# Expert weights converted to bf16 in device memory ahead of the expert stages, with the projection stages reordered

## What was changed

Every expert's weights are copied memory to memory with a cast to bf16, into one row of 12288 elements per partition, by three DMAs per expert that GpSimd issues: four in each of the 16 convolution passes and the other 32 behind the convolution loop for layer 0; one in each of the 16 passes of the query projection and the other 80 behind the attention code for layer 1. Three semaphore keys go round, so a conversion waits for the third before it. An expert's slot is then filled by one bf16 copy on the sync engine, or for an overflow tile by one gather of GpSimd. In `mixer_out` the transposes of tile i-1 go ahead of the last projection group of tile i, its logits behind that group and ahead of tile i's layer norm; the logits are computed transposed (36 rows) and turned back two tiles later. The first expert's load is issued in tile 2 of `mixer_out` instead of before it.

```diff
+    wbf = [dtmp(f"wbf{i}", [NEXP * 128, 12288], BF16)[0] for i in range(2)]
+    B_wbf = [[Buf(f"wbf{i}_{e}") for e in range(NEXP)] for i in range(2)]
...
-        def post(i):
+        def turn(i):
...
+        def logits(i):
+            n = tiles[i][1]
             P, Bp = pl.get()
-            S.group(PE, [lambda e, kc=kc: e.matmul(P[0:n, 0:36], lhsT=hTf[:, kc, 0:n], rhs=wrt[:, kc, :], start=(kc == 0), stop=(kc == NJ - 1)) for kc in range(NJ)],
+            S.group(PE, [lambda e, kc=kc: e.matmul(P[0:36, 0:n], lhsT=wrt[:, kc, :], rhs=hTf[:, kc, 0:n], start=(kc == 0), stop=(kc == NJ - 1)) for kc in range(NJ)],
                     reads=[BhT, Bwr], writes=[Bp])
+            lt, Blt = lgt.get()
+            S.op(ACT, lambda e: e.copy(lt[:, 0:n], P[0:36, 0:n]), reads=[Bp], writes=[Blt])
+            lts[i] = (lt, Blt)
+
+        def logits_rows(i):
+            n = tiles[i][1]
+            lt, Blt = lts.pop(i)
+            P, Bp = pq.get()
+            S.op(PE, lambda e: e.transpose(P[0:n, 0:36], lt[:, 0:n], ident[0:36, 0:36]), reads=[Blt, B_cf], writes=[Bp])
...
             for q in range(4):
+                if q == 1 and i > 1:
+                    logits_rows(i - 2)
+                if q == 3 and i > 0:
+                    turn(i - 1)
...
+            if i > 0:
+                logits(i - 1)
             ln_rows(r, Br, n, g, b)
             hb, Bhb = hbt.get()
             S.op(ACT, lambda e: e.copy(hb[0:n, :], r[0:n, :]), reads=[Br], writes=[Bhb])
-            if i > 0:
-                post(i - 1)
             load(i + 2)
+            if i == 2:
+                X.load(1)
...
                 if kind == 'e':
-                    S.copy(POOL, dst, w2_d[l, e * 128:(e + 1) * 128, :], f'v{s}', writes=[Bc])
+                    S.copy(SP, t[:, :], wbf[l][e * 128:(e + 1) * 128, :], f'w{s}', reads=[B_wbf[l][e]], writes=[Bt])
                 else:
                     ix, Bix = self.idx
-                    S.gather(dst, w2_f, ix[:, 2, e:e + 1], 2 * NEXP * 128 - 1, f'v{s}', reads=[Bix], writes=[Bc])
+                    S.gather(t[:, :], wbf[l][:, :], ix[:, e:e + 1], NEXP * 128 - 1, f'wx{s}', reads=[Bix] + B_wbf[l], writes=[Bt])
+
+    todo = [[(e, c) for e in range(NEXP) for c in range(3)] for _ in range(2)]
+
+    def convert(l, n):
+
+        for _ in range(min(n, len(todo[l]))):
+            e, c = todo[l].pop(0)
+            if c < 2:
+                src = w13_d[l, e * 256:(e + 1) * 256, :].rearrange("(p a) m -> p a m", a=2)[:, c, :]
+            else:
+                src = w2_d[l, e * 128:(e + 1) * 128, :]
+            S.copy(POOL, wbf[l][e * 128:(e + 1) * 128, c * 4096:(c + 1) * 4096], src, f'cv{(e * 3 + c) % 3}', accw=[B_wbf[l][e]])
...
     for j in range(NJ):
         loadw(j + 1)
+        convert(0, 4)
...
     while pending:
         conv(*pending.pop(0))
 
+    convert(0, 3 * NEXP)
...
     for j in range(NJ):
         loadq(j + 1)
+        convert(1, 1)
...
         stage_V(k)
+    convert(1, 3 * NEXP)
```

More of the change, by code:

```diff
@@ L252, in build @@
     w2_d = din("w2", [2, NEXP * 128, 4096])
-    w13_f = w13_d.rearrange("l r m -> (l r) m")
-    w2_f = w2_d.rearrange("l r m -> (l r) m")
     wr_d = din("wr", [2, 128, NJ * 36])
@@ L370, in ln_rows, with mixer_out @@
              reads=[Brs, b[1]], writes=[Br])
-    def mixer_out(layer, tiles, lhs, lhsB, w, Bw, bsp, Bbsp, resid, resid_B, out_i):
-        g, b = load_gb(f'mix{layer}', XS2 + 4096)
+    def mixer_out(layer, tiles, lhs, lhsB, w, Bw, bsp, Bbsp, resid, resid_B, out_i, X):
         rts = Rot([M.put(f"rt{layer}_{i}", [128, D], XS2 + 20480 + i * 8192) for i in range(3)])
@@ L380, in mixer_out @@
         lgall, Blg = M.put(f"lgall{layer}", [128, len(tiles), 36], XS2 + 63744)
-        S.copy(SP, wrt[:].rearrange("p k m -> p (k m)"), wr_d[layer], 'wrt', writes=[Bwr])
-        S.op(DVE, lambda e: e.memset(lgall[:].rearrange("p t m -> p (t m)"), 0.0), writes=[Blg])
+        lgt = Rot([M.put(f"lgt{layer}_{i}", [36, 128], XS2 + 65184 + i * 512) for i in range(2)])
+        assert XS2 + 66208 <= BSP0
         pr = prot([0, 1, 2, 3])
-        pt = prot([4, 5, 6])
-        pl = prot([7])
+        pt = prot([4, 5])
+        pl = prot([6])
+        pq = prot([7])
         hr, Bhr = hres[out_i]
@@ L388, in mixer_out @@
         cur = {}
+        lts = {}
         def load(i):
@@ L413, in mixer_out @@
         load(1)
+        S.copy(SP, wrt[:].rearrange("p k m -> p (k m)"), wr_d[layer], 'wrt', writes=[Bwr])
+        g, b = load_gb(f'mix{layer}', XS2 + 4096)
+        S.op(DVE, lambda e: e.memset(lgall[:].rearrange("p t m -> p (t m)"), 0.0), writes=[Blg])
         for i, (c0, n) in enumerate(tiles):
@@ L425, in mixer_out @@
             S.op(ACT, lambda e: e.copy(hb[0:n, :], r[0:n, :]), reads=[Br], writes=[Bhb])
-            if i > 0:
-                post(i - 1)
             load(i + 2)
+            if i == 2:
+                X.load(1)
             S.copy(SP, hr[row0(layer, i):row0(layer, i) + n, :], r[0:n, :], f'hr{i % 3}', reads=[Br], accw=[Bhr])
             S.copy(SP, hw[row0(layer, i):row0(layer, i) + n, :], hb[0:n, :], f'hw{i % 2}', reads=[Bhb], accw=[Bhw])
-        post(len(tiles) - 1)
+        last = len(tiles) - 1
+        logits_rows(last - 1)
+        turn(last)
+        logits(last)
+        logits_rows(last)
         return lgall, Blg
@@ L451, in add_slot @@
             i = len(self.slots)
-            w13 = M.put(f"w13_{self.layer}_{i}", [128, NJ, 512], off, BF16)
-            w2 = M.put(f"w2_{self.layer}_{i}", [128, 2, D], off + 16384, BF16)
-            self.slots.append((w13, w2))
+            t, Bt = M.put(f"wex_{self.layer}_{i}", [128, 12288], off, BF16)
+            self.slots.append((t[:, 0:8192].rearrange("p (k m) -> p k m", k=NJ), t[:, 8192:12288].rearrange("p (f d) -> p f d", f=2), t, Bt))
         def load(self, upto):
@@ L460, in load @@
                 s = i % NSLOT
-                (a, Ba), (c, Bc) = self.slots[s]
+                t, Bt = self.slots[s][2:]
                 kind, e = self.order[i]
                 l = self.layer
[L464 to L473, removed]
                 if kind == 'e':
-                    S.copy(POOL, dst, w2_d[l, e * 128:(e + 1) * 128, :], f'v{s}', writes=[Bc])
+                    S.copy(SP, t[:, :], wbf[l][e * 128:(e + 1) * 128, :], f'w{s}', reads=[B_wbf[l][e]], writes=[Bt])
                 else:
                     ix, Bix = self.idx
-                    S.gather(dst, w2_f, ix[:, 2, e:e + 1], 2 * NEXP * 128 - 1, f'v{s}', reads=[Bix], writes=[Bc])
+                    S.gather(t[:, :], wbf[l][:, :], ix[:, e:e + 1], NEXP * 128 - 1, f'wx{s}', reads=[Bix] + B_wbf[l], writes=[Bt])
[8 more added lines that the diff above has]
+            S.copy(POOL, wbf[l][e * 128:(e + 1) * 128, c * 4096:(c + 1) * 4096], src, f'cv{(e * 3 + c) % 3}', accw=[B_wbf[l][e]])
     def route(layer, NT, lgall, B_lga, X, nprefetch):
@@ L498, in route @@
         idst, Bidst = wt("idst", [128, NTI], U32)
-        widx, Bwidx = wt("widx", [128, 3, nov], U32)
+        widx, Bwidx = wt("widx", [128, nov], U32)
         rec, Brec = wt("rec", [128, NT, 2, 4])
@@ L632, in route @@
         dve(lambda e: e.tensor_scalar(out=wrow[:], in0=ej[:], scalar1=128.0, scalar2=cfv('pidx'), op0=ALU.mult, op1=ALU.add), [Bej, B_cf], [Bwrow])
-        dve(lambda e: e.tensor_scalar(out=wrow[:], in0=wrow[:], scalar1=layer * NEXP * 128.0 - OOB, scalar2=None, op0=ALU.add), [], [Bwrow])
+        dve(lambda e: e.tensor_scalar(out=wrow[:], in0=wrow[:], scalar1=-OOB, scalar2=None, op0=ALU.add), [], [Bwrow])
         dve(lambda e: e.tensor_tensor(out=wrow[:], in0=wrow[:], in1=vj[:], op=ALU.mult), [Bvj], [Bwrow])
         dve(lambda e: e.tensor_scalar(out=wrow[:], in0=wrow[:], scalar1=OOB, scalar2=None, op0=ALU.add), [], [Bwrow])
-        for h in range(2):
-            dve(lambda e: e.tensor_scalar(out=widx[:, h, :], in0=wrow[:], scalar1=2.0, scalar2=float(h), op0=ALU.mult, op1=ALU.add), [Bwrow], [Bwidx])
-        dve(lambda e: e.tensor_copy(out=widx[:, 2, :], in_=wrow[:]), [Bwrow], [Bwidx])
+        dve(lambda e: e.tensor_copy(out=widx[:], in_=wrow[:]), [Bwrow], [Bwidx])
         X.idx = (widx, Bwidx)
@@ L699, in experts @@
             t = tile_of[i]
-            (w13, Bw13), (w2, Bw2) = X.slots[i % NSLOT]
+            w13, w2, _, Bw = X.slots[i % NSLOT]
             gather(i + AHEAD)
@@ L707, in experts @@
                     S.group(PE, [lambda e, kc=kc: e.matmul(PH[:, c:c + 128], lhsT=w13[:, kc, c:c + 128], rhs=xt[:, kc, :], start=(kc == 0), stop=(kc == NJ - 1)) for kc in range(NJ)],
-                            reads=[Bw13, Bxt[0], Bxt[1]], writes=[Bph] if c == 0 else [], accw=[] if c == 0 else [Bph])
+                            reads=[Bw, Bxt[0], Bxt[1]], writes=[Bph] if c == 0 else [], accw=[] if c == 0 else [Bph])
             s_, Bs = sa.get()
@@ L717, in experts @@
                 S.group(PE, [lambda e, f=f: e.matmul(P[:, :], lhsT=hd[:, f, :], rhs=w2[:, f, q * 512:(q + 1) * 512], start=(f == 0), stop=(f == 1)) for f in range(2)],
```

(9 more changed lines are left out.)

## The program it belongs to

```python
for layer in range(DEPTH):
    if layer < N_A:
        mix = conformer_conv(h, ...)            # 2048 -> 4096, GLU, depthwise conv 31, LN, silu, 2048 -> 2048
    else:
        att = swa_with_sinks(q, k_sh, v_sh, sinks[bi])
        mix = att.reshape(...) @ w_o[bi] + b_o[bi]
    h = layer_norm(ALPHA * h + mix, ...)
    ffn = hier_moe(h, ...)   # router logits: 4 groups + 32 experts; top-1 group, top-2 experts in it
    h = layer_norm(ALPHA * h + ffn, ...)
...
hid = silu(xt @ w1[e]) * (xt @ w3[e]) * gate    # 2048 -> 256, per expert
out = hid @ w2[e]                               # 256 -> 2048
```

## The kernel as it stood

| | us |
|---|---|
| median of 3 runs (lowest, highest) | 3609.49 (3608.63, 3613.03) |
| the profiled execution, time | 3610.79 |
| the profiled execution, span of its slowest core | 3609.3 |
| spans of the 8 cores | 3555.8 to 3609.3 |
| chain: first and last long convolution group of layer 0 | 119.20 and 568.66 |
| chain: routing table written, layer 0 and layer 1 | from 1066.25 and from 2774.97 |
| chain: first expert matmuls, layer 0 and layer 1 | 1117.04 and 2826.26 |
| chain: first long wait of the sum behind the experts, layer 0 and layer 1 | 1783.33 and 3485.63 |

### One profiled run, no edit

The page is one execution under the profiler, slowest core; times in us unless marked ns, Lnnn a source line. Parts: engine busy times, 40 slices in busy tenths (PEclk is TensorE's granted clock), DMA queues, the critical chain, the costliest instruction groups (busy, mean ns, idle before and its releaser), DMA issues.

```text
span 3609.3 us, 41357 instructions; the slowest of 8 cores (3555.8 to 3609.3 us)
## 1 busy us (share of the span) xinstructions
PE 2293.7 (64%) x15629; PEld 1307.3 (36%) x15629; DVE 1131.5 (31%) x1556; ACT 745.9 (21%) x1197; POOL 468.8 (13%) x581
## 2 busy tenths in 40 slices
PE   5999996467644337777415887998764433577630
PEld 3555552144433225555313331113442322355520
DVE  3222214522241112222285335444224111122248
ACT  1011004310111112222121115773011111122210
POOL 1000000000014123433100000000001311233300
PEclk9999998767656668888757995557766666788875
DMA  9411110321276999999674225005126799899966
GB/s 159 80 27 36 36 24 1 89 88 59 76 124 132 192 189 184 178 179 180 146 267 137 47 41 105 1 1 143 59 76 122 132 183 183 177 180 184 176 189 258
DMA packets 98659, 436.20 MB, mean 121 GB/s; under 512 B 40784, under 2 KB 41424, under 8 KB 51888
## 3 DMA queue, kind: packets, MB, share of 16 engines
q0 software_dynamic: 78688, 304.57, 46.6%
q1 hardware_dynamic: 19776, 128.99, 10.4%
HBM read 844.50 MB, written 145.70 MB: 274 GB/s over the span
## 4 chain that ended last, share of the span: by engine, by line
PE 42%; DMA 36%; DVE 9%; issue 8%; ACT 4%; another core or an unknown queue 1%; POOL 1%; DVEq 0%; SPq 0%; ACTq 0%; POOLq 0%
DMA ysc<-y,g_idst 27%; PE ps L419 7%; PE ps L860 6%; PE ps L873 3%; PE ps L876 3%; PE ps L407 3%; PE ps L1021 3%; PE ps L707 2%; DMA c_yb<-ysc 2%; DVE lnst L361 2%; PE ps L717 1%; DMA tbl<-g_rec,g_row 1%; DMA xs<-xe 1%; PE ps L988 1%; DMA wsl<-win 1%
## 5 line engine op out<-in xcount | busy, mean ns | idle before, releaser
L717 PE MATMUL ps<-w,hid 128*128 128x512 bf16 x776 | 268.8, 509 | 429.9 <-ACT xT L690 415.8
L707 PE MATMUL ps<-xT,w 128*128 128x128 bf16 x6208 | 408.8, 227 | 78.4 <-issue 75.8
L707 PEld LDWEIGHTS ps<-xT,w 128*128 128x128 bf16 x6208 | 385.0, 102 | 130.5 <-issue 116.8
L725 DVE TENSOR_SCALAR y<-ps,g_tabs 128x512 f32<-128x512 f32 x194 | 138.0, 747 | 756.1 <-ACT y L723 729.6
L717 PEld LDWEIGHTS ps<-w,hid 128*128 128x128 bf16 x776 | 86.6, 120 | 566.3 <-issue 536.3
L723 ACT ACTIVATE y<-ps,g_tabs 128x512 f32<-128x512 f32 x194 | 133.3, 687 | 734.2 <-DMA ysc<-y,g_idst 638.3
L860 PE MATMUL ps<-yb,diag 128*128 128x512 bf16 (+1 forms) x1488 | 261.8, 333 | 2.5 <-DVE yb L889 2.5
L687 PE MATMUL ps<-cb_sb,xg 128*128 128x128 bf16 x1552 | 133.4, 245 | 152.3 <-DMA xg<-hrow,g_itok 122.9
L154 POOL DMA_DIRECT2D w<-w x192 | 107.0, 566 | 685.8 <-DVE lgall L382 284.6
L164 POOL DMA_INDIRECT ysc<-y,g_idst x97 | 98.6, 1016 | 665.8 <-ACT xT L690 549.9
L860 PEld LDWEIGHTS ps<-yb,diag 128*128 128x128 bf16 x1488 | 134.2, 97 | 124.0 <-issue 5.1
(11 more groups left out here) (193 smaller groups left out, 2897.2 us busy)
## 6 DMA issues: line engine op xcount, KB each, us to landing
w<-w POOLq DMA_DIRECT2D x192, 1024.0 KB
hres<-rt SPq DMA_DIRECT2D x17, 1024.0 KB, 8.9
c_h<-hres SPq DMA_DIRECT2D x17, 1024.0 KB, 6.5
c_ya<-ysc SPq DMA_DIRECT2D x17, 1024.0 KB, 9.1
c_yb<-ysc SPq DMA_DIRECT2D x17, 1024.0 KB, 11.8
wsl<-win POOLq DMA_DIRECT2D x16, 1024.0 KB, 8.4
rt<-xe SPq DMA_DIRECT2D x9, 1024.0 KB, 6.8
hrow<-hbt SPq DMA_DIRECT2D x17, 512.0 KB, 9.5
```

Source lines behind the costliest of these rows:

```text
L707: S.group(PE, [lambda e, kc=kc: e.matmul(PH[:, c:c + 128], lhsT=w13[:, kc, c:c + 128], rhs=xt[:, kc, :], start=(kc == 0), stop=(kc == NJ - ...
L717: S.group(PE, [lambda e, f=f: e.matmul(P[:, :], lhsT=hd[:, f, :], rhs=w2[:, f, q * 512:(q + 1) * 512], start=(f == 0), stop=(f == 1)) for ...
L725: S.op(DVE, lambda e: e.tensor_scalar(out=dst, in0=P[:, :], scalar1=gate, scalar2=None, op0=ALU.mult), **kw)
```

## Expected

The prediction took the software DMA queue to bound the two expert stages. From the time before it summed -310 (experts), -95 (projection), +50 (convolution) and +140 (layer 1) to -215, or 3395 us, 8 times in 10 between 3240 and 3620.

## On the chip

Change in run time: +2.4%.

| | before | after |
|---|---|---|
| median (lowest, highest), us | 3609.06 (3603.64, 3613.03) | 3686.69 (3683.52, 3737.21) |
| spans of cores 0 to 3 in the profiled execution | 3555.8 to 3609.3 | 3579.2 to 3592.0 |
| spans of cores 4 to 7 in the profiled execution | 3583.5 to 3592.5 | 3667.3 to 3735.7 |

The change made the kernel slower, by some 1.6 to 3.2%: ratio 1.0241, 95% interval 1.0162 to 1.0319 (the medians alone give 1.0215). The profiled execution after took 3737.21 us, 50 us above the median, and its page is of core 7, the slowest: its stage times are an upper end, and the three cores beside it end 45 to 68 us earlier.

A forecast was written before the change was run, and what follows sets the result against it.

The forecast's parts named there:

- The price of one conversion: For each of 192 casts of 1 MiB output: about 6 us at the casting queue's rate, 7 with writing to memory.
- Convolution, forecast +50 us: Layer 0's convolution: four casts and one weight load, some 35 us, against PE's 34 us a pass; plus 50 us.
- Layer 1 up to its experts, forecast +140 us: Layer 1 before its experts: some 80 casts on GpSimd end near 2910 us, routing scatters behind them; plus 140 us.
- Expert stages, forecast -310 us: Both expert stages: bf16 weights take about 9 us an expert instead of 18, leaving PE the bound; minus 310 us.
- Reordered projection, forecast -95 us in layer 0 and hidden in layer 1: Projection stages: transposes no longer wait for ScalarE, minus 95 us in layer 0; layer 1's gain hidden by casts.
- The other side: Casts at 9.6 us each: convolution +180 us, layer-1 routing about 290 us later, ending near 3680 us; slower given 0.19.

## Afterwards

### Why the prediction was wrong

The forecast was 3395 us, 215 us less than before; measured were 3686.69 us, 78 us more than before. The main cause: a memory-to-memory conversion costs 9.4 to 9.7 us, not the 7 us that the sum took, and 192 of them lay on stages that could not take them. With the conversions left out, but for those of one expert a layer, and the same bytes loaded, the kernel took 2965.7 us: they cost 721 us, and the bf16 loads gave back 409 against the reordered projection alone, which took 3374.9 us. Between the forecast change of -215 us and the +126 us of the profiled executions lie 341 us; 150 of them are in the convolution and 172 in layer 1 up to its experts, the two stages whose length the price of a conversion sets.

- **The price of one conversion: the step that failed.** The 7 us were read from the casting queue's mean, 304.57 MB written in 46.6% of the span, two thirds of it expert weights cast into on-chip memory (192 MiB), with one more microsecond for writing to memory; no row gave that microsecond. The runs fit a price by read and written bytes of memory together: under the attention 3 MiB took 9.4 us (336 GB/s), and plain copies of 2 MiB there took 6.4 us (328 GB/s). Six under way instead of three left the pace alone. The rows on hand would have given the size, as an estimate: the casting queue's 181 GB/s written are 362 GB/s of f32 read, the sync queue moved 343 GB/s, and 3 MiB at 343 to 362 GB/s take 8.7 to 9.2 us. Whether the cast itself adds anything was not run; with PE idle up to about 1 us of 9.7 stays unexplained by bytes. The Trainium skill's page "HBM Reference", section "Specifications (TRN2)", gives about 358 GB/s of memory bandwidth for a core when both cores of a pair stream; the trace agrees, with 345 GB/s read and written on average over the whole span of the changed kernel. No run here tells the memory's limit from one of the DMA engines, which show a share of 1.00 in either case.
- **Convolution, forecast +50 us.** It took 200 us more (710 instead of 510). The sum took four conversions and one weight load for 35 us a pass, about PE's own 34; they took 44 (710 / 16). The weight load stands behind the conversions on GpSimd, and PE waited 174.9 us for it.
- **Layer 1 up to its experts, forecast +140 us.** It took 312 us more. That the routing scatters stand on GpSimd behind some 80 conversions was seen rightly; the conversions ended near 3050 us and not 2910, and PE waited 340 us for the first token gather. With the conversions and bf16 loads in layer 0 alone the kernel took 3476.0 us: net of their gain, layer 0's cost 101 us against the reordered projection alone, and layer 1's another 211.
- **Expert stages, forecast -310 us.** The mechanism was right. On the slowest core the stages gave 174 and 153 us, but that the sum came out is in part luck: from first gather to the sum behind the experts, core by core, the two stages together gave 476 to 496 us on cores 0 to 3, 355 to 394 on cores 4 to 6 and 315 on core 7. On the slowest core the DMA share there fell from 0.94 and 0.95 to 0.67 and 0.66, and PE, 357 of 500 us busy in layer 0, is now the fuller of the two.
- **Reordered projection, forecast -95 us in layer 0 and hidden in layer 1.** The mechanism was right and the size was not: alone, the reorder brought the kernel to a ratio of 0.9335, some 240 us, of which 139 in layer 0 (393 instead of 532 us from the convolution to the first gather). The tile fell from 37.5 to 21.3 us: beside the pause of 10 us the logits halved (7.0 to 3.7 us), and the granted clock rose from 0.70 to 0.96 in that stage. In the changed kernel only 44 of the 139 us were left, a loss that the sum had put at nothing: the 32 conversions behind the convolution run in this stage. The first tiles still followed one another after 21.3 us, the later ones after 35 to 39. There ScalarE waited 70 us in 1000 to 1100 us for the stores of earlier bf16 tiles and VectorE 70 us for the loads of the residual; a 1 MiB store landed after 35.9 us (median of both layers), 8.9 before.
- **The other side was in the text.** It priced a conversion by written bytes too at 9.6 us, with 180 us in the convolution and 290 in layer 1, and gave 3680 us; 200 and 312 were measured. That the total came out within 7 us is partly luck, as its gain of 95 us for the reorder was 44. It should have been the likeliest case: a cast into on-chip memory reads 2 MiB of memory, one into memory reads 2 and writes 1, and the expert stages before already stood at a DMA share of 0.94.

Open: of the 312 us that the conversions and bf16 loads cost against the reorder alone, some 90 are a difference between the two sets of four cores. In all runs of the changed kernel cores 4 to 7 end some 80 to 105 us behind cores 0 to 3, which end at about the time before (3579 to 3592 us in the profiled execution). They fall behind in the expert stages, where PE has become the fuller engine: layer 0's took 426 to 442 us on cores 0 to 3 and 474 to 501 on cores 4 to 7. The same split stands in every run with bf16 loads, and in no stage with casting loads. In the three such runs on one chip (conversions in layer 0 alone, none, plain copies) it is cores 0 to 3 that are behind (471 to 494 us against 418 to 430); with six conversions under way, on another chip, cores 4 to 7. So the set may go with the chip, which was not tried, and the cause is open. With the reorder alone the cores lie within 45 us. Without this difference the change would have ended near the time before: the conversions would still have eaten the 240 us of the reorder. Whether layer 1's conversions would cost less if the routing scatters were issued ahead of some of them was not tried either.

### What to carry to other kernels

Price a memory-to-memory conversion by all bytes that it reads and writes, and compare its total with the idle DMA time of the stages that are to hide it, stage by stage: here the 96 conversions of a layer needed some 930 us (96 x 9.7) of full DMA time. Before the change the DMA engines were idle for about 755 us from the convolution to the experts of layer 0 (0.75 of 510 us and 0.70 of 532) and about 663 us from there to the experts of layer 1 (0.64 of 1036). Conversions on a queue also delay whatever that queue issues next, so look for the loads and scatters behind them. And try the parts of a change apart: here the reordered projection gained 240 us, and the conversions with their bf16 loads took 312.

### What was not expected of the hardware

- With the projection reordered so that PE does not pause, the granted clock of that stage was 0.96 instead of 0.70. Behind a pause of 10 us the router logits ran at 0.50 (1.2 GHz) and took 7.0 us, and the projection group behind them 5.55 us; without the pause they took 3.7 and 3.62. So the pause cost more than its own length. The logits were also turned round, but that is not what halved them: turned round, they took 6.60 us at 0.55 in the changed kernel and 3.69 at 1.00.
- A conversion's landing grew from 33.4 to 63.4 us with six under way instead of three, while the pace stayed at 9.7 and 9.5 us: here the landing time told how many stood in the queue, and only the spacing told the price.
- The expert stages with bf16 loads took some 50 us longer on four of the eight cores than on the other four, in both layers. In the changed kernel the mean granted clock over layer 0's stage was 0.91 on core 5 and on core 1 alike. Which four are behind differed between runs; the cause is open.
